# A two-layer decoder step on one core: routing by logit columns, norms applied after the transposes, loads moved between stages

## What was changed

- **Memory.** One tile `arena` for the whole program in place of a tile for each stage. Expert ring, transposes, router weights and part of the attention's data have fixed places in it, so that a stage can load what a later one reads.
- **Pool stage.** ACT issues four of the first eight pages, SP the other four. The router weights of layer 0 are loaded here. SP issues the ten units of expert weights after the stores of the pooling state, no longer before them.
- **Routing.** PE transposes `H` itself, at once. POOL multiplies the router weights with the gain (20 columns padded to 32). Eight matmuls with 32-column weights over all 320 rows go in turn to four quarters of PE's columns (`score`); DVE copies the sums (`LT`), and three matmuls with a constant (`gather32`) add the quarters and turn them back to rows of logits. DVE multiplies these with the rows' scales. ACT forms the high parts from `H` and the scale, DVE the low parts (`low_part`); both are without the gain, which ACT now applies in the copies of the gathered rows. ACT issues the spill. In layer 0 slices 8 to 15 stand in the routing and 16 to 23 in the experts' block.
- **Attention.** `norm_transpose` is gone. `w_kv` is loaded at the end of the experts of layer 0, into ring slots that are used up. `project` starts with transposes of `H`; the row scale is applied when ACT copies the products. `w_qg` is loaded at the start of `project`. The router weights of layer 1 are loaded behind `w_o`.
- **Fallback** `moe_over`: it applies gain and scale itself.

```diff
@@ pool_mixer
-            ahead.load_pages(sp, I, M, 0)
+            ahead.load_pages(sp, I, M, 0, range(0, NPAGE, 2), ahead.raw_in[0])
...
-            ahead.load_pages(sp, I, M, 1)
-            for n in range(ahead.FREE):
-                load_unit(sp, I, M, 0, n)
+            sp.dma_start(router_place(M).rearrange("p k n -> p (k n)"), I["router_rows"][0]).then_inc(consts_in, 16)
+            ahead.load_pages(sp, I, M, 1, range(NPAGE), ahead.raw_in[1])
...
+            for n in range(ahead.FREE):
+                load_unit(sp, I, M, 0, n)
             sp.wait_ge(stored, 16 * (2 + NSEQ))
...
         def _(act):
+            act.wait_ge(ahead.pages_in, 16)
+            ahead.load_pages(act, I, M, 0, range(1, NPAGE, 2), ahead.odd_in)
@@ ffn_front, ACT
+            square_rows(0, 0)
+            square_rows(1, 2)
+            for i in range(NT):
+                copy_turned(i)
+            act.wait_ge(by_dve, NT)
+            act.wait_ge(by_act, NT)
+            act.dma_start(M["spill"], XT[:, :, :].rearrange("p k t -> p (k t)")).then_inc(spilled, 16)
+            act.wait_ge(scaled, 1)
+            act.activation(stat[:, 8:8 + NT], stat[:, 4:4 + NT], ACT.Sqrt).then_inc(rooted, 1)
+            act.wait_ge(scale_in, 1)
+            for i in range(NT):
+                copy_high(i)
@@ ffn_front, PE
                 for k in range(KD):
-                    last = pe.matmul(ps[4][0:rows, 32 * i:32 * i + NG + NE], XT[:, k, i * P:i * P + rows], WR[:, k, :],
-                                     start=(k == 0), stop=(k == KD - 1))
+                    last = pe.matmul(ps[0][32 * (k % 4):32 * (k % 4) + 32, 0:TOK], WR[:, k, :], XT[:, k, :],
+                                     start=(k < 4), stop=(k >= 4))
+                last.then_inc(columns, 1)
+            def rows_of_logits():
+                pe.wait_ge(lt_ready, 1)
+                for i, rows in enumerate(TILE_ROWS):
+                    last = pe.matmul(ps[1][0:rows, 32 * i:32 * i + NG + NE], LT[:, i * P:i * P + rows], const(M, "gather32"),
+                                     start=True, stop=True)
+                last.then_inc(logits, 1)
@@ low_part, called twice by ffn_front and once by moe, on DVE
+    nc.vector.scalar_tensor_tensor(dst, H[0:rows, i, :], stat[0:rows, 12 + i:13 + i], XP[0:rows, 0, i, :].bitcast(F32),
+                                   ALU.mult, ALU.subtract).then_inc(done, 1)
@@ moe, SP and ACT
+            if layer == 0:
+                words = RW[:, :, :, :].rearrange("p r a n -> p (r a n)")
+                for c in range(3):
+                    at = KD * TOK + Map.WKV + c * 4096
+                    sp.wait_ge(used, UNITS * (PAIRS - 1) + max(0, (at + 4095) // (2 * D) - 3))
+                    sp.dma_start(words[:, at:at + 4096].rearrange("p (k n) -> p k n", k=KD),
+                                 I["w_kv"].rearrange("(k p) n -> p k n", p=P)[:, :, c * 512:(c + 1) * 512]).then_inc(M["kv_in"][c], 16)
...
-                    A.copy(XS[:, c, :], ps[5 + n % 3][:, 0:BATCH * CAP]).then_inc(xs, 1)
+                    A.activation(XS[:, c, :], ps[5 + n % 3][:, 0:BATCH * CAP], ACT.Copy, scale=gT[:, gi, c:c + 1]).then_inc(xs, 1)
@@ project, SP, PE and ACT
+            for c, (at, end) in enumerate(((0, 512), (512, NH * HD + 3 * NH))):
+                sp.dma_start(WQG[:, :, at:end], I["w_qg"][0].rearrange("(k p) n -> p k n", p=P)[:, :, at:end])\
+                    .then_inc(weights_in[3 + c], 16)
...
+            turn_rows(0)
+            turn_rows(1)
             for i in range(NT - 1):
                 for c in orders[i]:
...
+                    if n == 1:
+                        turn_rows(2)
+                    if c == 0:
+                        pe.wait_ge(kv_copied, 2 * i + 2)
...
-                        nc.scalar.copy(dst, src).then_inc(copied if last else parts, 1)
+                        act.activation(dst, src, ACT.Copy, scale=stat[r, 12 + i:13 + i]).then_inc(copied if last else parts, 1)
```

More of the change, by code:

```diff
@@ L509, in ffn @@
         }
-        with region(nc, M, f"f{layer}", 5376):
+        with region(nc, M, f"f{layer}", RING * 2 * D, 5376):
             ffn_front(nc, I, M, R, layer)
@@ L537, in _ @@
         def _(sp):
-            sp.dma_start(gain, I["norm_ffn"][layer:layer + 1, :].broadcast_to([P, D])).then_inc(gain_in, 16)
-            for cols, name in ((slice(0, NG), "router_group"), (slice(NG, NG + NE), "router_expert")):
-                sp.dma_start(WR[:, :, cols], I[name][layer].rearrange("(k p) n -> p k n", p=P)).then_inc(w_in, 16)
             if layer:
@@ L1144, in expert, with spread_scales @@
                         last.then_inc(y_ready, 1)
-            over_list(pe, expert)
+            def spread_scales():
+                pe.wait_ge(diag, NT)
+                for i, rows in enumerate(TILE_ROWS):
+                    last = pe.matmul(ps[7][:, i * P:i * P + rows], const(M, "ones", rows), DG[0:rows, i, 0:rows],
+                                     start=True, stop=True)
+                last.then_inc(wide, 1)
+            over_list(pe, expert, spread_scales)
         @block.scalar
@@ L1327, in _, with turn_rows @@
         def _(pe):
+            def turn_rows(i):
+                rows = TILE_ROWS[i]
+                for half in range(2):
+                    m = 2 * i + half
+                    if m >= 4:
+                        pe.wait_ge(kv_copied, m - 3)
+                        pe.wait_ge(q_copied, m - 3)
+                    for k in range(4):
+                        c = 4 * half + k
+                        last = pe.transpose(ps[4 + m % 4][:, k * rows:(k + 1) * rows],
+                                            H[0:rows, i, c * P:(c + 1) * P], ident[0:rows, 0:rows])
+                    last.then_inc(x_turned, 1)
+            turn_rows(0)
+            turn_rows(1)
             for i in range(NT - 1):
@@ L1386, in _ @@
             for i, rows in enumerate(TILE_ROWS):
+                act.activation(scratch[0:rows, :], H[0:rows, i, :], ACT.Square, accum_out=stat[0:rows, i:i + 1]).then_inc(summed, 1)
+                act.wait_ge(summed, i + 1)
+            act.wait_ge(mean, 1)
+            act.activation(stat[:, 8:8 + NT], stat[:, 4:4 + NT], ACT.Sqrt).then_inc(root, 1)
+            act.wait_ge(scale_in, 1)
+            for i, rows in enumerate(TILE_ROWS):
                 flat = HEADS[0:rows, i].rearrange("p h d -> p (h d)")
```

331 lines of the change are left out of this document (158 added, 173 removed).

## The program it belongs to

```python
def rms_norm(x, g):
    y = x * lax.rsqrt(jnp.mean(x * x, axis=-1, keepdims=True) + EPS) * g

def hmoe(xn, r_group, r_expert, w_gu, w_down):
    pg = softmax(x2 @ r_group); g_val, g_idx = top_k(pg, 1)
    le = (x2 @ r_expert).reshape(n, 4, 4); pe = softmax(le of the best group)
    e_val, e_idx = top_k(pe, 2)                      # 2 experts of that group
    for e in range(16):
        gu = x2 @ w_gu[e]
        y = y + comb[:, e:e+1] * ((silu(gu[:, :512]) * gu[:, 512:]) @ w_down[e])

for layer in range(2):
    if layer == 0: h = h + pool_mix(rms_norm(h, norm_mix[0]), ...)
    else:
        kv = rms_norm(h, kv_norm) @ w_kv             # 1024 x 1536
        qg = rms_norm(h, norm_mix[1]) @ w_qg         # 1024 x 1072
        h = h + attention(...) @ w_o
    h = h + hmoe(rms_norm(h, norm_ffn[layer]), ...)
```

## Where the time went without the edit

| | us |
|---|---|
| median of 3 runs | 1103.32 |
| lowest, highest | 1102.24, 1104.89 |
| the profiled execution, its own time | 1101.55 |
| its span, first to last instruction | 1099.7 |
| PE busy | 979.4 (89% of the span) |
| PEld busy | 537.5 (49%) |
| DVE busy | 345.0 (31%) |
| ACT busy | 268.4 (24%) |

### One profiled run, no edit

How to read it: one execution, slowest core, us unless ns; L and a number is a source line. 1 busy time by engine, 2 the same in 40 slices (tenths; PEclk the granted TensorE clock), 3 DMA queues, 4 the chain that set the end, 5 groups by cost and what they waited for, 6 DMA issues and landing times. The chain is left out here.

```text
span 1099.7 us, 14759 instructions
## 1 busy us (share of the span) xinstructions
PE 979.4 (89%) x5628; PEld 537.5 (49%) x5629; DVE 345.0 (31%) x960; ACT 268.4 (24%) x594; POOL 30.0 (3%) x81
## 2 busy tenths in 40 slices
PE   3959999999996499969999999689967999999994
PEld 3858433343332244449876778446536333333332
DVE  2324022212223304450344442456526022312222
ACT  1120211121111101230366562256422211111110
POOL 0010000000000000030000000000002000000000
PEclk9978999999999599976999996699996999999998
DMA  9962899999991934258648633030018999999993
GB/s 331 402 206 96 329 409 409 410 409 408 409 409 66 347 124 201 118 131 264 205 141 269 224 126 108 2 152 2 1 52 337 409 409 409 409 409 409 409 409 127
DMA packets 98329, 288.53 MB, mean 262 GB/s; under 512 B 16384, under 2 KB 21632, under 8 KB 97223
## 3 DMA queue, kind: packets, MB, share of 16 engines
q1 hardware_dynamic: 98255, 287.53, 69.4%
HBM read 280.49 MB, written 15.50 MB: 269 GB/s over the span
## 5 line engine op out<-in xcount | busy, mean ns | idle before, releaser
L889 PE MATMUL bank<-weight_ring,moe_gatheredT 128*64 128x512 f32 x1024 | 240.6, 601 | 0.7 <-DMA weight_ring<-in_w_gate_up 0.7
L889 PEld LDWEIGHTS bank<-weight_ring,moe_gatheredT 128*64 128x64 f32 x1024 | 65.9, 136 | 130.3 <-issue 127.2
L930 PE MATMUL bank<-weight_ring,moe_hiddenT 128*64 128x512 f32 x512 | 113.6, 595 | 1.2 <-DMA weight_ring<-in_w_down 1.2
L1063 DVE TENSOR_TENSOR residual<-bank,residual 128x512 f32<-128x512 f32 (+1 forms) x96 | 65.2, 688 | 57.8 <-PE bank L952 57.8
L1668 PE MATMUL bank<-arena_b 128*128 128x256 f32 x320 | 79.2, 390 | 0.7 <-DMA arena_b<-in_pages_raw 0.7
L252 PE MATMUL bank<-weight_ring 128*128 128x256 f32 x192 | 50.8, 430 | 28.5 <-DMA weight_ring<-in_pages_raw 16.6
L1041 DVE TENSOR_TENSOR moe_hidden<-moe_silu,bank 128x256 f32<-128x256 f32 x32 | 13.5, 422 | 191.7 <-ACT moe_silu L988 191.7
L952 PE MATMUL bank<-moe_down_parts,moe_scatter 128*128 128x512 f32 (+1 forms) x192 | 67.1, 439 | 4.5 <-DVE moe_down_parts L1054 4.5
L930 PEld LDWEIGHTS bank<-weight_ring,moe_hiddenT 128*64 128x64 f32 x512 | 35.5, 137 | 65.5 <-issue 65.2
L988 ACT ACTIVATE moe_silu<-bank 128x256 f32<-128x256 f32 x32 | 12.3, 383 | 219.9 <-PE bank L889 219.9
L1668 PEld LDWEIGHTS bank<-arena_b 128*128 128x128 f32 x320 | 58.5, 193 | 8.9 <-issue 1.0
(11 more groups left out here) (313 smaller groups left out, 1121.0 us busy)
## 6 DMA issues: line engine op xcount, KB each, us to landing
weight_ring<-in_w_gate_up SPq DMA_DIRECT2D x128, 1024.0 KB, 18.4
weight_ring<-in_w_down SPq DMA_DIRECT2D x64, 1024.0 KB, 18.4
arena_b<-in_pages_sel SPq DMA_DIRECT2D x64, 256.0 KB, 3.7
arena_b<-in_pages_raw SPq DMA_DIRECT2D x40, 256.0 KB, 3.0
out_new_win_sample<-in_state_win SPq DMA_DIRECT2D x1, 8064.0 KB
weight_ring<-in_pages_raw SPq DMA_DIRECT2D x24, 256.0 KB, 4.8
arena_b<-in_w_kv SPq DMA_DIRECT2D x3, 2048.0 KB, 14.9
arena_b<-in_win_keysT SPq DMA_DIRECT2D x8, 512.0 KB, 4.5
```

What stands on the lines that cost most here:

```text
L889: last = pe.matmul(ps[e % 2][g * CAP:(g + 1) * CAP, :], XS[:, k, x * CAP:(x + 1) * CAP], w[:, :, g, :], start=(k == 0), stop=(k == KD - 1))
L930: last = pe.matmul(ps[3 + half][x * CAP:(x + 1) * CAP, :], HT[:, x, c % 2, (c // 2) * CAP:(c // 2 + 1) * CAP], RW[:, (n + x) % RING, c % 2 ...
L1063: V.tensor_tensor(hv, scatter_bank(p, m)[0:rows, :], hv, ALU.add).then_inc(added, 1)
```

## A guess before measuring

Beside the expert stages at 409 GB/s, it saw four stretches of waits and PE work, partly at half clock. Terms -7.8 - 9.5 - 14 - 9 = -40.3 took the median from 1103.3 to 1063.0 us, range 1056 to 1073.

## Timing with the edit

Run time went down by 3.4%.

The changed kernel takes 1067.63 us (median of 4 runs, 1064.24 to 1069.13) against 1104.11 for the kernel before on the same chip, a ratio of 0.9663 with a 95% interval of 0.9632 to 0.9695. The forecast said 1063.0, range 1056 to 1073. In medians 36.5 us came out of 40.3. The profiled execution of after took 1068.13 (span 1066.3), 33.4 less than that of before.

What follows compares the result with a forecast made beforehand.

Steps and rivals of the forecast that it cites:

- A: Pool stage, stores first and pages split: the next block starts at 56.8 instead of 64.6, -7.8 us.
- B: Routing of layer 0, block start to first gather: 37.5 us instead of 47.0, -9.5.
- C: Attention's start to its first product: 4.7 us instead of 18.0, -13.3, with PE's clock -14.
- D: Routing of layer 1: experts start 7.8 us earlier, 7.0 with a fallen clock; the end moves by -9.
- the split pages: Pool stage: four of eight page loads issued on ACT let PE start 0.7 us sooner, bounds 0 and 1.5.
- slices 16 to 23, 14.1: Layer 0's experts' block, behind the hidden store's wait: 64 instructions take 14.1 us.
- Rival 4: Attention's projections give back the head start of C, for q gains or `w_qg`: up to +9 us, 1072; chance 0.09.
- that gap closes: the end moves by -9: Layer 1, before the experts: the DMA engines' idle gap closes, so the end moves by -9 us, bounds -5 and -10.5.
- (1): Routing of layer 1: the spill waits for SP's five units, +3 us, 1066; chance 0.10.
- (2): Routing: scoring not in quarters, +3.2 us in B, about as much in D, or clock falls, +3 to 5; 1071; chance 0.13.
- (3): Pool stage ends late all the same, as SP is held back with the units: +7.8 us, 1071; chance 0.08.
- (6): Experts: the scaled copy of gathered rows binds, slower than before; at 4 us per copy 1117; chance 0.01.

Runs made afterwards that it cites:

- experiment 1: The changed kernel with SP issuing the ten expert weight units before the pooling state's stores again: 1077.1 us, ratio 0.9744.
- experiment 5: The changed kernel with three of layer 1's 96 weight units loaded sooner, in the attention's last block: 1063.56 us, ratio 0.9621.
- kv_late: The changed kernel with `w_kv` loaded at the start of the projections instead of at the end of layer 0's experts: 1071.55 us, ratio 0.9692.
- the eighth kernel: The changed kernel with three weight units loaded sooner and four filling products of 240 columns at each place: 1061.23 us, ratio 0.9605.
- the ninth kernel: Like the eighth kernel, but with the first sequence's pages on SP's queue alone: 1058.21 us, ratio 0.9574.

## Review

### Why the prediction came out as it did

It was right in sign and range, 4.6 us too low. Part of that nearness is luck: in the profiled executions the terms missed by 8.7 us one way (A 0.8, B 1.3, C 0.8, the rest of the attention 1.5, D 2.6, the end 1.7), and 1.9 came back between B and C from something that the forecast did not have. Step by step:

**A.** The store order was right, in size too (57.6 against 56.8; experiment 1). The term that failed is the split pages: 0.7 us sooner was forecast, 0.64 later measured. The starts in thirteen traces, split and unsplit, 16.7 to 17.6, say that nothing as small as 0.7 can be had or read there. The gap at the block's change was 0.3 instead of 0.7.

**B.** The scores (1.28 against 1.1), the 2.6 of transposes (2.55) and the experts' block (22.3 after the block's start against 22.9) came out. The failed term is "slices 16 to 23, 14.1": 15.74. The forecast took full clock for the whole part and gave reasons for its start alone; behind the wait for the store the clock fell. Filling the wait gave 14.05. The forecast's split of this gain (4, 5 to 6 and 2.7, less 1.7) adds up to 10 to 11, not to the 9.5 of its count from the block's start; the count is what the sum used.

**Between B and C** the forecast had nothing. Here a gain of 3.0 came from a faster change of block (see below), less 1.6 for the scatter at half clock; 0.5 is left that no row names.

**C.** 4.9 against 4.7 for the first product. What was wrong is the 0.7 of clock added to 13.3: the clock was at 0.50 for all of it. The head start was kept but for 1.5 us. From the block's start to the routing of layer 1 it took 445.9 to 448.4 us in eight kernels with the same attention, 447.6 in after: the 1.5 is within this scatter. Rival 4 did not happen.

**D.** The experts' start moved by 7.9, as worked out, though at half clock and not at full: the 8.6 against 8.7 of the logits' copy rests on DVE and ACT more than on PE. The failed step is the last: "that gap closes: the end moves by -9". The gap did close, and for that very reason no more than 6.4 came: with the DMA engines full from 791 to 1043 us, 252 us at 405 GB/s, the end stands at 260 us after the block's start, however far below 17.7 the experts' start is (table of experiment 5). The forecast took the whole shift as a shift of the end and then added 1.2 us for the closed gap, where the bytes had to be counted from the block's start. Three units loaded ahead gave 4.1 of this back.

**The end.** The last scatter took 4.61 instead of 3.05 in after, 4.60 in the second profile of the same kernel, and 3.04 in kv_late. The forecast had no term for the clock outside the four parts.

The rivals: the spill did not wait (1), but its price was too low: 4.9 in one layer, not 3. The quarters ran (2), and their price of 3.2 was met in layer 0 (3.4); the clock did fall in the routing of layer 1. The stage did not end late (3); its price of 7.8 was measured as 9.6, as B's clock hangs on it. The scaled copy took 687 ns against 683 forecast and held nobody up (6).

### To carry to other kernels

Where a stage streams weights at the full rate of the DMA engines, count its bytes from the first load on: work done sooner ahead of it counts only until the engines have no gap left, and after that only loads moved into an earlier idle stretch help. Before a PE wait of about 2 us that is followed by PE work on the critical path, filling products of the right length can keep the clock, here 1.6 to 1.7 us at each place where it had fallen; measure one such product first, since four times the length turned the gain into a loss here, and count what the added code does elsewhere (next section). A block's start and its closing DMA are where tuned kernels still give time: look at what each block waits for last.

### What was not expected of the hardware

**The change of block reads code.** From the last residual add of layer 0 to the attention's first instruction it took 6.25 us before and 3.22 in after. It took 3.22 or 3.23 in all nine traces of changed kernels without filling products, and 6.24 to 6.45 in the four with them. In the DMA view of 338 to 341.5 us of after there is one load of instructions, and two in 334 to 341 us of the eighth kernel (the kernel before has two as well, at 354.9 and 358.0):

```profile
q8 instruction: 1, 0.02, 2.5%
```

```profile
GB/s 0 0 0 0 0 0 0 0 0 0 0 0 0 0 0 0 0 0 94 0 0 0 0 0 0 0 0 0 0 0 0 0 0 0 0 0 94 0 0 0
...
q8 instruction: 2, 0.03, 1.8%
```

The two loads stand one behind the other, 3.2 us apart. So code before a block's end may cost 3 us by where it leaves the next block's instructions. That the loads cause the wait is read from this agreement; no kernel was made that moves the code alone. Nor is it all loss. In the kernels without filling another load of instructions follows 5.5 to 5.7 us after the attention's start (13.8 in kv_late), and PE pauses for 0.5 to 1.1 us behind its first four transposes, for nothing that the profile names (the row at 343.84 of after: 1.11). The four with filling have neither. Two rows of the ninth kernel:

```profile
341.83 3.65 PE L1359 MATMUL bank<-constants,residual 128*128 128x128 f32 x16 [7.88 <-PEq L201]
...
345.27 7.23 PE L1382 MATMUL bank<-arena,upper_b 128*128 128x512 f32 x16
```

Their first product comes 3.3 to 3.5 us after the start instead of 4.3 to 4.8, and from the start to the routing of layer 1 they take 442.7 to 445.0 us instead of 445.9 to 448.4. So what the filled kernels lost at the change of block came back, in part at once and about whole by the end of the attention; why the later part came back is open.

**The price of a filling product.** A product of 128x480 columns in 32-bit floats took 0.84 us, one of 240 columns 0.47 (8 rows in 1.89). The Trainium skill ("FP8 and Floating Point Precision", section "TensorE Precision Notes") says that such a product passes the array four times: by an estimate from it four times 480 columns at 2.4 GHz are 0.80 us, so the trace agrees, and the estimate of 0.2 in the expectations had counted one pass.

**A start that scatters.** Between copies of the same first 17 us PE's first product began anywhere from 16.70 to 17.42 us.
